# Nineteenth weight slot with refills by halves, up and hidden activations by column halves, and the last expert position by output halves onto a residual in PSUM

## The chip, the cores and the metric

The kernel runs on one core of one Trainium2 chip. Times are device microseconds (us) of one execution; the median of several executions is the metric, and lower is better. TensorE (PE) does the matmuls, VectorE (DVE), ScalarE (ACT) and GpSimd (POOL) the element-wise work, and SyncE (SP) issues most transfers from HBM.

## The reference

One transformer block on 256 tokens of width 1024, in float32. Two mixers (a gated delta rule and stick-breaking attention) are projected, gated, added and multiplied with `w_out`; then come a layer norm, a router that picks two of 16 experts for each token, the expert layer, and a second layer norm. What the change touches is the second part:

```python
x = layer_norm(DEEPNORM_ALPHA * x + mix, ln1_g[l], ln1_b[l])
combine = shared_grouped_router(x, w_router, router_bias)
h = silu(einsum('bsd,edf->bsef', x, w_gate)) * einsum('bsd,edf->bsef', x, w_up)
ffn = einsum('bsef,efd->bsd', h * combine[..., None], w_down)
x = layer_norm(DEEPNORM_ALPHA * x + ffn, ln2_g[l], ln2_b[l])
```

Each expert has `w_gate` and `w_up` of 1024 x 512 and `w_down` of 512 x 1024, 6 MiB in all, and all 16 experts are read: 96 MiB.

## The kernel before

Each engine has its own program, written out by hand, and semaphores tie them together; no scheduler moves anything. Up to about 250 us the kernel does the mixers, the first layer norm and the router. After that it works through eight expert **positions** of two experts each: six written out (positions 0 to 5), one in a loop that runs once with these inputs (position 6), and the last (position 7). The two experts of a position are e = 0 and 1. Up to 64 tokens of each are packed side by side, so a matmul of expert 0 writes PSUM rows 0 to 63 and its twin of expert 1 rows 64 to 127.

PE's program for a position (`experts`) is: gate with the first half of the 1024 inputs (`gate_or_up(0, 0)`, L1004), then `scatter(prev)`, which adds the previous position's output back to token order (L1032 with the rounded part `yh`, L1035 with the rest `yl`), then two transposes of the token selection `SEL` into bank 1 (L1053), gate with the second half, up with both halves (L1004), in odd positions and in the loop a gather of the next tokens in two parts (L970), the transposes of the hidden activations `hid` (L1065), and down in two halves of the 512 hidden rows (`down`, L1017). Gate is collected in PSUM bank 0, up in bank 1, down in banks 3 and 4 (output columns 0 to 511 and 512 to 1023).

Between these, ACT copies the transposed selection to SBUF (`SELT`, L1400), computes `silu_g` (L1405), copies the transposed hidden activations (`ht`, L1411), and rounds the output to `yh` (L1424), both output halves as soon as down is done. DVE multiplies up with `silu_g` into `hid` in one operation of 512 columns (L2024), computes `yl` (L2034), and adds the scattered output from PSUM to the running sum `r2` in four operations (L2019). `residual()` (L1941, L1943) scales `r2` at the start with two rows `lnp`, which two transfers of 512 KB each spread over all partitions.

In the last position PE scatters only after all of down (`scatter_last`, L1042). DVE then adds each of the four pieces to `r2` (L2041), takes its statistics (L1796), and finishes the norm: `norm_stats`, `centre` (L1805), `scale` (L1811), and four transfers out.

The expert weights come in 96 loads of 1 MiB, twelve to a position in the order gate, up, down. SP issues them in a fixed order into a ring of 18 slots (`RING`, `slots`); a load waits until PE has used what was in its slot (`used`), at L468. Four loads are issued early, the next fourteen as regions of the first part come free, and the others as PE uses up slots. SP's queue takes a load only when there is room, so a row of SP can be long without any wait.

Of the kernel before, what the change touches and what calls it, by code (L numbers as in the profile page):

```python
# [31 lines left out]
P = 128  # L32
D = 1024
# [25 lines left out]
RING = 18  # L59
# [65 lines left out]
def hybrid_moe_block(nc, consts, x, w_in, conv_w, dn_a_log, dn_dt_bias, dn_norm_w, p_a, p_b, w_out,  # L125
                     ln1_g, ln1_b, w_router, router_bias, w_gate, w_up, w_down, ln2_g, ln2_b, out):
    ctx = ExitStack()
    with ctx:
# [33 lines left out]
        slot_at += [R_QKV + 8 * KB, R_QKV + 16 * KB, R_SQ, R_QKV]  # L162
# [61 lines left out]
        lnp = place("lnp", [P, 2, D], R_B[3])  # L224
        lnp2 = place("lnp2", [P, 2, D], slot_at[LOADS])
# [9 lines left out]
        gbrow = place("gbrow", [P, P], R_SV + 512)  # L235
# [14 lines left out]
        yh = place("yh", [P, D], R_B[3], F32R)  # L250
        yl = place("yl", [P, D], R_B[3] + 4 * KB, F32R)
        y_last = place("y_last", [P, D], R_B[3])
        spill = place("spill", [P, 2 * 16 * 16], R_B[5])
        route = place("route", [P, 512], R_B[5] + 2 * KB)
# [45 lines left out]
        assert at[0] <= 512  # L300

        psum = ctx.enter_context(nc.psum_tensor("psum", [P, 8, 512], F32))
        bank = [psum[:, i, :] for i in range(8)]

# [3 lines left out]
        def quad(t, j):  # L308
# [9 lines left out]
        used = [sem(f"used{e}") for e in range(2)]  # L318

# [3 lines left out]
        cw_psum, cw_sb, pads = sem("cw_psum"), sem("cw_sb"), sem("pads")  # L323
        proj_a, proj_sb = sem("proj_a"), sem("proj_sb")
        ba_psum, ba_sb = sem("ba_psum"), sem("ba_sb")
# [12 lines left out]
        u0_sb, s1_sb, r1_sb, qs_sb = (sem(n) for n in ("u0_sb", "s1_sb", "r1_sb", "qs_sb"))  # L338
        vn_sb, o_psum, o_sb, osq_sb, rms_in, rms_done, on_sb = (sem(n) for n in (
            "vn_sb", "o_psum", "o_sb", "osq_sb", "rms_in", "rms_done", "on_sb"))  # L340
# [8 lines left out]

        router_psum = sem("router_psum")  # L350
        gw_sb, lgT_sb, logit_sb, lgt_sb, z0_sb, z1_sb, x1h_sb, r2_init, pick_sb = (sem(n) for n in (
            "gw_sb", "lgT_sb", "logit_sb", "lgt_sb", "z0_sb", "z1_sb", "x1h_sb", "r2_init", "pick_sb"))
# [5 lines left out]
        y_half = [sem(f"y_half{e}") for e in range(2)]  # L358
        yh_sb, yl_sb, sc_psum, sc_done = (sem(n) for n in ("yh_sb", "yl_sb", "sc_psum", "sc_done"))
# [42 lines left out]
        def slot_of(kind, prev, m):  # L402
            if kind == "fixed":
                return (LOADS * (prev + 1) + m) % RING
            return m if kind == "loop" else (LOADS + m) % RING

        def landed(eng, kind, prev, m):
            s = slot_of(kind, prev, m)
            if kind == "fixed":
                n = (LOADS * (prev + 1) + m) // RING + 1  # L410
            elif kind == "loop":
                n = prev
            else:
                n = (LOADS * (LOOP_POS + 1) + m) // RING + 1 if m < RING - LOADS else prev
            eng.wait_ge(slot_in[s], n * 16)
# [44 lines left out]
        def _(sp):  # L460
# [10 lines left out]

            def load_first(n):
                load(n, n, slice(n % 2, n % 2 + 1))
# [30 lines left out]
            def first_free(n):  # L504
                if n == 4:
                    sp.wait_ge(on_sb, 2)
                elif n == 6:
                    sp.wait_ge(halves_used, PB0 + 2)
                elif n == 7:
                    sp.wait_ge(halves_used, PA0 + 2)  # L510
                elif 8 <= n < 16:
                    sp.wait_ge(halves_used, WO0 + (n - 8) // 2 + 1)
                elif n == 16:
                    sp.wait_ge(halves_used, PRE)

            for n in range(NSLOT, LOADS * LOOP_POS):
                pos, m = n // LOADS, n % LOADS
                if n < RING:
                    first_free(n)
                else:  # L520
                    sp.wait_ge(used[m % 2], 6 * ((n - RING) // LOADS) + (n - RING) % LOADS // 2 + 1)
# [4 lines left out]
            with sp.Fori(LOOP_POS - 1, last_prev) as prev:  # L526
                pair = [sp.value_load(small_i[0:1, bass.ds((prev - (LOOP_POS - 1)) * 2 + e, 1)], min_val=0, max_val=NE - 1)
                        for e in range(2)]
                for m in range(LOADS):
                    sp.wait_ge(used[m % 2], prev * 6 + (m // 2 + 1))  # L530
                    load(slot_of("loop", prev, m), m, bass.ds(pair[m % 2], 1))
            for m in range(LOADS):
                if m < RING - LOADS:
                    n = LOADS * (LOOP_POS + 1) + m - RING
                    sp.wait_ge(used[m % 2], 6 * (n // LOADS) + n % LOADS // 2 + 1)
# [1548 lines left out]
```

## Time and profile before

| | us |
|---|---|
| median of three executions (483.62 to 485.15) | 484.67 |
| the profiled execution, its own time | 485.58 |
| its span, from the first to the last instruction | 482.5 |
| first expert matmul | 250.8 |
| last matmul of down ends | 467.27 |

The profiled execution took 0.91 us more than the median, and 3.1 us of it lie outside its span. Start times below are counted from the start of the span. A matmul in float32 leaves two records in the trace, one in the rounded format `fp32r` one; records of twin matmuls start together.

### The profile page before, as it was taken

How to read it: one execution, taken by the hardware profiler on the slowest of the kernel's cores; microseconds unless marked ns; L12 is line 12 of the kernel's file. 1: busy time of each engine (PE TensorE's matmuls, PEld its weight loads, DVE VectorE, ACT ScalarE, POOL GpSimd, SP SyncE). 2: the span in 40 equal slices, each digit the busy share in tenths (PEclk: the TensorE clock that was granted, in tenths of full speed). 3: DMA queues.
4: the chain of work that ended last, by engine and by line, in shares of the span. 5: the costliest groups of instructions: out<-in, count | busy, mean ns of one | idle time of the engine just before them, and what ended most of it. 6: DMA issues, size and time to landing. Idle time of an engine off the chain costs nothing.

```text
span 482.5 us, 7404 instructions
## 1 busy us (share of the span) xinstructions
PE 453.9 (94%) x3103; PEld 311.6 (65%) x3103; DVE 237.4 (49%) x403; ACT 178.8 (37%) x231; POOL 76.0 (16%) x46
## 2 busy tenths in 40 slices
PE   8899999999899999999999999989999999999690
PEld 5899989888898999897773346434543435353230
DVE  3589685876675634788673822303112122213017
ACT  4645578487677656633331102101210102011010
POOL 0743443141432143212000000000000000000001
PEclk9999999999999999999999999999999999999997
DMA  8955766735322433779998999999999999999942
GB/s 257 325 173 170 262 197 241 261 92 169 91 88 88 134 130 95 274 278 404 400 392 299 407 387 404 396 398 405 393 407 403 386 409 392 399 401 395 407 199 87
DMA packets 71777, 138.69 MB, mean 287 GB/s; under 512 B 4993, under 2 KB 23745, under 8 KB 71745
## 3 DMA queue, kind: packets, MB, share of 16 engines
q1 hardware_dynamic: 68272, 136.32, 77.0%
q10 hardware_dynamic: 3472, 1.91, 1.4%
q8 instruction: 24, 0.39, 0.3%
q14 instruction: 9, 0.07, 0.0%
HBM read 137.17 MB, written 1.05 MB: 286 GB/s over the span
## 4 chain that ended last, share of the span: by engine, by line
PE 79%; DMA 10%; DVE 5%; ACT 2%; issue 2%; SPq 1%; POOL 0%; DVEq 0%; ACTq 0%
PE psum L1004 20%; PE psum L555 11%; PE psum L557 10%; PE psum L556 10%; PE psum L1017 10%; DMA wexp<-in_w_gate_dram 4%; DMA wexp<-in_w_down_dram 3%; PE psum L970 3%; DMA wraw<-in_w_in_dram 3%; PE psum L1032 2%; PE psum L1035 1%; PE psum L650 1%; PE psum L633 1%; PE psum L722 1%; PE psum L1065 1%
## 5 line engine op out<-in xcount | busy, mean ns | idle before, releaser
L1004 PE MATMUL psum<-wexp,xg 128*64 128x512 f32 x512 | 113.9, 594 | 3.5 <-DMA wexp<-in_w_up_dram 2.8
L555 PE MATMUL psum<-xh,whi 128*128 128x256 f32 x288 | 83.6, 290 | 2.1 <-DVE wlo L1570 1.0
L1004 PEld LDWEIGHTS psum<-wexp,xg 128*64 128x64 f32 x512 | 37.5, 137 | 72.2 <-issue 72.2
L1443 POOL TENSOR_TENSOR wlo<-wraw,whi 128x512 fp32r<-128x512 f32 x30 | 61.7, 2057 | 127.8 <-ACT whi L1115 115.1
L556 PE MATMUL psum<-xl,whi 128*128 128x256 f32 x288 | 81.4, 283 | 0.0
L557 PE MATMUL psum<-xh,wlo 128*128 128x256 f32 x288 | 81.4, 283 | 0.0
L1500 DVE TENSOR_TENSOR wlo<-wraw,whi 128x1536 fp32r<-128x1536 f32 x28 | 54.9, 1962 | 20.9 <-ACT whi L1115 20.8
L1115 ACT CAST whi<-wraw 128x2048 fp32r<-128x2048 f32 x28 | 53.4, 1908 | 17.7 <-DMA wraw<-in_w_in_dram 16.4
L1017 PE MATMUL psum<-wexp,ht 128*64 128x512 f32 x256 | 56.9, 595 | 2.3 <-issue 1.5
L555 PEld LDWEIGHTS psum<-xh,whi 128*128 128x128 f32 x288 | 55.1, 191 | 4.3 <-issue 2.7
L556 PEld LDWEIGHTS psum<-xl,whi 128*128 128x128 f32 x288 | 55.1, 191 | 0.2 <-issue 0.2
L557 PEld LDWEIGHTS psum<-xh,wlo 128*128 128x128 f32 x288 | 55.1, 191 | 0.0
L1483 POOL TENSOR_TENSOR small<-small,cst 128x1 f32<-128x1 f32 x4 | 3.2, 789 | 250.3 <-DVE small L1802 250.3
L1017 PEld LDWEIGHTS psum<-wexp,ht 128*64 128x64 f32 x256 | 20.0, 137 | 32.8 <-issue 32.4
L2024 DVE SCALAR_TENSOR_TENSOR hid<-silu_g,small,psum 128x512 f32<-128x512 f32 x8 | 6.0, 748 | 65.6 <-PE psum L1004 65.6
L2034 DVE TENSOR_TENSOR yl<-psum,yh 128x512 fp32r<-128x512 f32 x14 | 9.6, 691 | 40.0 <-ACT yh L1424 39.8
L1424 ACT CAST yh<-psum 128x512 fp32r<-128x512 f32 x14 | 8.2, 586 | 45.0 <-PE psum L1017 45.0
L1385 ACT ACTIVATE xg<-psum,gbT 128x256 f32<-128x256 f32 (+1 forms) x20 | 8.8, 522 | 38.5 <-PE psum L970 38.5
L970 PE MATMUL psum<-SEL,x1h 128*128 128x256 f32 (+1 forms) x80 | 19.6, 287 | 0.3 <-DVE SEL L1912 0.3
L2019 DVE TENSOR_TENSOR r<-r,psum 128x512 f32<-128x512 f32 x28 | 17.3, 680 | 4.7 <-PE psum L1035 4.7
L970 PE MATMUL psum<-SEL,x1l 128*128 128x256 f32 (+1 forms) x80 | 18.9, 278 | 0.0
L1400 ACT CAST SELT<-psum 128x256 fp32r<-128x256 f32 x8 | 3.0, 373 | 39.8 <-PE psum L1053 39.8
(342 smaller groups left out, 701.9 us busy)
## 6 DMA issues: line engine op xcount, KB each, us to landing
wexp<-in_w_gate_dram SPq DMA_DIRECT2D x32, 1024.0 KB, 14.6
wexp<-in_w_up_dram SPq DMA_DIRECT2D x32, 1024.0 KB, 14.0
wexp<-in_w_down_dram SPq DMA_DIRECT2D x32, 1024.0 KB, 14.8
wraw<-in_w_in_dram SPq DMA_DIRECT2D x20, 1024.0 KB, 5.2
wraw<-in_w_out_dram SPq DMA_DIRECT2D x4, 1024.0 KB, 5.9
wraw<-in_p_b_dram SPq DMA_DIRECT2D x2, 1024.0 KB, 5.4
wraw<-in_p_a_dram SPq DMA_DIRECT2D x2, 1024.0 KB, 5.1
wraw<-in_w_in_dram SPq DMA_DIRECT2D x3, 512.0 KB, 9.0
```

Source lines behind the costliest of these rows:

```text
L555: mm(o, wh, vh, start=start, stop=False)
L556: mm(o, wh, vl, start=False, stop=False)
L557: return mm(o, wl, vh, start=False, stop=stop)
L970: last = mm(o, x1[:, t, kt * P:(kt + 1) * P], SEL[:, t, 0:n * P], start=(t == 0 and x1 is x1h), stop=(t == TT - 1 and x1 is x1l))
L1004: last = mm(bank[w][rows, :], xg[:, kt, mine], weights(kind, prev, 4 * w + 2 * h + e, 4)[:, k, :], start=(kt == 0), stop=(kt == KD - 1))
L1017: last = mm(bank[3 + o][rows, :], ht[:, k, rows], weights(kind, prev, 8 + 2 * h + e, 2)[:, kk, o * 512:(o + 1) * 512], start=(k == 0), sto ...
L1032: mm(b, SELT[:, ts], yh[:, os_], start=True, stop=False)
L1115: nc.scalar.copy(whi[:, n % NSLOT, :], raw_half(n)).then_inc(hi_done, 1)
L1443: nc.gpsimd.tensor_tensor(wlo[:, s, LO_CUT:], raw_half(n)[:, LO_CUT:], whi[:, s, LO_CUT:].bitcast(F32), ALU.subtract).then_inc(lo_pool, 1)
L1500: v.tensor_tensor(wlo[:, s, 0:LO_CUT], raw_half(n)[:, 0:LO_CUT], whi[:, s, 0:LO_CUT].bitcast(F32), ALU.subtract).then_inc(lo_vector, 1)
L2019: v.tensor_tensor(rs, rs, bank[[2, 7, 5, 6][m]], ALU.add).then_inc(sc_done, 1)
L2034: v.tensor_tensor(yl[:, os_], bank[3 + o], yh[:, os_].bitcast(F32), ALU.subtract).then_inc(yl_sb, 1)
```

## The change

- **Ring.** `RING` becomes 19; the new slot lies in a region that is free from load 6 on. Loads 15 to 20 are issued as two transfers of 512 KB. The first half of loads 19 and 20 waits only for the first two gate steps of position 0 (`early_used`).
- **Residual rows.** The two spread transfers for `lnp` go. In their place `residual_rows(0)` and `residual_rows(1)` spread the rows with eight small matmuls each into banks 3 and 4 and banks 5 and 6. The first set stands in place of 8 of 28 matmuls that keep PE busy before the router's result; the second stands in position 0 between the two gate halves.
- **Up and hid by column halves.** Up is computed as two sets of 256 columns, the first into bank 1 and the second into bank 4, and `hid` in two DVE operations, its transposes in two pairs, and `ht` in two ACT copies. Down starts on the first.
- **Scatter by halves.** `yh` and `yl` have room for one output half. The first half is scattered after gate's first half; the second half is rounded then and scattered after gate's second half. The transposes of `SEL` now stand behind that, right ahead of up.
- **Last position.** `residual(o)` multiplies the identity with `r2` into the banks in which the scatter then adds up (two matmuls ahead of each half of up). Down runs by output halves (`down_last`), the last two loads hold output columns 512 to 1023 of both experts, and the first scatter stands before the last four matmuls of down. DVE takes the statistics and centres straight from PSUM and no longer adds.

```diff
-RING = 18
+RING = 19
...
+                elif i == 0:
+                    sp.wait_ge(early_used[n - RING], 1)
...
+            def up(h):
+                for e in range(2):
+                    landed(pe, kind, prev, 4 + 2 * h + e)
+                for c_ in range(2):
+                    cs_ = slice(c_ * S, (c_ + 1) * S)
+                    for k in range(4):
+                        kt = 4 * h + k
+                        for e in range(2):
+                            last = mm(up_bank[c_][rows, 0:S], xg[:, kt, mine],
+                                      weights(kind, prev, 4 + 2 * h + e, 4)[:, k, cs_], start=(kt == 0), stop=(kt == KD - 1))
...
+            def residual_rows(i):
+                for k in range(KD):
+                    at = i * KD + k
+                    last = mm(quad(bank[3 + 2 * i + k // 4], k % 4), cst[0:2 * KD, at:at + 1].to_broadcast([2 * KD, P]),
+                              gbrow[0:2 * KD, :], start=True, stop=True)
...
-                gate_or_up(0, 0)
+                gate(0)
                 pe.wait_ge(xgb_sb, pos + 1)
+                if first:
+                    residual_rows(1)
+                else:
+                    scatter(prev, 0)
+                gate(1)
                 if not first:
-                    scatter(prev)
+                    scatter(prev, 1)
                 pe.wait_ge(cg_sb, pos + 1)
                 for t in range(TT):
                     last = tr(bank[1][:, t * P:(t + 1) * P], SEL[:, t, at_:at_ + P].bitcast(F32), ident)
                 last.then_inc(selt_psum, 1)
-                gate_or_up(0, 1)
                 pe.wait_ge(selt_sb, pos + 1)
-                gate_or_up(1, 0)
-                gate_or_up(1, 1)
+                if kind == "last":
+                    pe.wait_ge(sc_done, pos * 4)
+                    residual(0)
+                up(0)
+                if kind == "last":
+                    residual(1)
+                up(1)
...
+                pe.wait_ge(ht_sb, pos * 2 + 1)
                 if kind == "last":
-                    pe.wait_ge(sc_done, pos * 4)
-                    scatter_last()
+                    down_last(0, range(0, 2))
+                    pe.wait_ge(ht_sb, pos * 2 + 2)
+                    down_last(0, range(2, KF))
+                    down_last(1, range(0, 2))
+                    scatter_last(0)
+                    down_last(1, range(2, KF))
+                    scatter_last(1)
...
+                act.wait_ge(ht_psum, pos * 2 + 2)
+                for c_ in range(2):
+                    nc.scalar.copy(ht[:, 2 * c_:2 * c_ + 2, :], quads(bank[0])[:, 2 * c_:2 * c_ + 2, :]).then_inc(ht_sb, 1)
...
-                            v.tensor_tensor(rs, rs, bank[[5, 6, 2, 7][m]], ALU.add).then_inc(sc_done, 1)
-                            half_stats(r2[:, t, :], t, o)
+                            v.bn_stats(st[:, t, o, :], bank[[5, 6, 2, 7][m]]).then_inc(bn_sem, 1)
```

PE's order in the last position before, from the end of the scatter on (`wexp` are weight slots, `cst` holds the identity, `r` is `r2`):

```order
L1035 MATMUL psum<-yl,SELT 128x512
L1053 MATMUL psum<-cst,SEL 128x128 [waits cg_sb]
L1053 MATMUL psum<-cst,SEL 128x128
L1004 MATMUL psum<-wexp_66,xg 64x512 [waits slot_in15,slot_in14]
L1004 MATMUL psum<-wexp_67,xg 64x512
...
L1004 MATMUL psum<-wexp_68,xg 64x512 [waits slot_in17,slot_in16,selt_sb]
```

The same place now:

```order
L1125 MATMUL psum<-yl,SELT 128x512
L1172 MATMUL psum<-cst,SEL 128x128 [waits cg_sb]
L1172 MATMUL psum<-cst,SEL 128x128
L1176 ISA [waits selt_sb]
L1180 REGISTER_ALU [waits yl_sb]
L1133 MATMUL psum<-r_123,cst 128x512 [waits sc_done]
L1133 MATMUL psum<-r_123,cst 128x512
L1088 MATMUL psum<-wexp_64,xg 64x256 [waits slot_in13,slot_in12]
```

Before, the second half of gate stood between the transposes and the matmul that waits for `selt_sb`; now nothing stands between them. In the last position the first `residual` matmul waits for `sc_done` besides.

PE's order at the very end of the last position before:

```order
L1017 MATMUL psum<-wexp_57,ht 64x512
L1017 MATMUL psum<-wexp_56,ht 64x512
L1017 MATMUL psum<-wexp_57,ht 64x512
L1078 REGISTER_ALU
L1040 REGISTER_ALU [waits sc_done]
L1042 MATMUL psum<-y_last,SELT 128x512 [waits yh_sb]
L1042 MATMUL psum<-y_last,SELT 128x512
```

And now:

```order
L1148 MATMUL psum<-wexp_70,ht 64x512 x3
L1157 MATMUL psum<-y_last,SELT 128x512 [waits yh_sb]
L1157 MATMUL psum<-y_last,SELT 128x512
L431 REGISTER_ALU
L1148 MATMUL psum<-wexp_52,ht 64x512 [waits slot_in0]
L1148 MATMUL psum<-wexp_52,ht 64x512 x3
L1157 MATMUL psum<-y_last,SELT 128x512 [waits yh_sb]
L1157 MATMUL psum<-y_last,SELT 128x512
```

The first scatter has moved ahead of four matmuls of down, and those four are all that needs the load that lands last.

## Rows read from the trace of the kernel before

**Rows 1.** Stretches of the span; columns: length, busy time (instructions) by engine, PE clock, DMA share, GB/s.

```profile
253.30:256.30 3.00, 3.00 (x16) 0.93 (x14) 2.93 (x4) 0.37 (x1) 0.00 (x0) 1.00 0.31 75
257.00:463.00 206.00, 196.82 (x1012) 86.45 (x1008) 50.00 (x111) 28.83 (x61) 0.00 (x0) 1.00 1.04 399
```

**Rows 2.** Timeline of PE, positions 6 and 7; start, length, line, count, idle before and releaser.

```profile
421.89 3.65 PE L1004 MATMUL psum<-wexp,xg 128*64 128x512 f32 x16 [0.15 <-DMA wexp<-in_w_up_dram]
437.55 3.65 PE L1004 MATMUL psum<-wexp,xg 128*64 128x512 f32 x16 [0.62 <-DMA wexp<-in_w_gate_dram]
...
443.40 3.65 PE L1004 MATMUL psum<-wexp,xg 128*64 128x512 f32 x16
447.92 3.65 PE L1004 MATMUL psum<-wexp,xg 128*64 128x512 f32 x16 [0.87 <-DMA wexp<-in_w_up_dram]
453.38 3.65 PE L1004 MATMUL psum<-wexp,xg 128*64 128x512 f32 x16 [1.81 <-DMA wexp<-in_w_up_dram]
...
463.62 3.65 PE L1017 MATMUL psum<-wexp,ht 128*64 128x512 f32 x16 [0.48 <-DMA wexp<-in_w_down_dram]
```

**Rows 3.** Timeline of PE in position 2.

```profile
307.74 0.38 PE L1053 MATMUL psum<-cst,SEL 128*128 128x128 f32 x2
308.05 10.52 PE L1004 MATMUL psum<-wexp,xg 128*64 128x512 f32 x48
319.51 0.66 PE L1065 MATMUL psum<-cst,hid 128*128 128x128 f32 x4 [0.94 <-DVE hid L2024]
...
320.88 7.09 PE L1017 MATMUL psum<-wexp,ht 128*64 128x512 f32 x32 [0.39 <-issue]
```

**Rows 4.** Timeline of ACT in position 2.

```profile
308.15 0.37 ACT L1400 CAST SELT<-psum 128x256 fp32r<-128x256 f32 x1 [5.05 <-PE psum L1053]
...
320.20 0.59 ACT L1411 COPY ht<-psum 128x512 f32<-128x512 f32 x1 [7.78 <-PE psum L1065]
```

**Rows 5.** Timeline of DVE in position 2.

```profile
318.71 0.75 DVE L2024 SCALAR_TENSOR_TENSOR hid<-silu_g,small,psum 128x512 f32<-128x512 f32 x1 [7.93 <-PE psum L1004]
```

**Rows 6.** Timeline of DVE in the last position.

```profile
443.06 2.48 DVE L2019 TENSOR_TENSOR r<-r,psum 128x512 f32<-128x512 f32 x4 [4.69 <-PE psum L1035]
```

**Rows 7.** Timeline of PE's weight loads (PEld), one pair of twins a row.

```profile
308.53 0.14 PEld L1004 LDWEIGHTS psum<-wexp,xg 128*64 128x64 f32 x2 [0.28 <-issue]
308.95 0.14 PEld L1004 LDWEIGHTS psum<-wexp,xg 128*64 128x64 f32 x2 [0.28 <-issue]
```

**Rows 8.** Timeline of PE in the first part: 256-column matmuls, one record each.

```profile
195.78 0.27 PE L556 MATMUL psum<-obl,whi 128*128 128x256 f32 x1
195.89 0.28 PE L557 MATMUL psum<-obh,wlo 128*128 128x256 f32 x1
```

**Rows 9.** Timeline of PE: eight 128-column float32 records, and the last scatter.

```profile
191.45 1.05 PE L858 MATMUL psum<-VN,QKT 128*128 128x128 f32 x8
...
467.20 3.70 PE L1042 MATMUL psum<-y_last,SELT 128*128 128x512 f32 x8
```

**Rows 10.** Timeline of ACT at the end of down.

```profile
467.37 0.59 ACT L1424 COPY y_last<-psum 128x512 f32<-128x512 f32 x1 [1.11 <-PE psum L1017]
```

**Rows 11.** Timeline of DVE in the last 14 us.

```profile
468.37 0.69 DVE L2041 TENSOR_TENSOR r<-r,psum 128x512 f32<-128x512 f32 x1 [10.31 <-PE psum L1042]
...
471.72 0.70 DVE L1796 BATCH_NORM_STATS2 small<-r 128x6 f32<-128x512 f32 x1
...
472.79 0.69 DVE L2041 TENSOR_TENSOR r<-r,psum 128x512 f32<-128x512 f32 x1
473.51 0.69 DVE L1796 BATCH_NORM_STATS2 small<-r 128x6 f32<-128x512 f32 x1
...
474.63 1.27 DVE L1805 SCALAR_TENSOR_TENSOR r<-r,small,lnp 128x1024 f32<-128x1024 f32 x1
475.94 1.41 DVE L1811 SCALAR_TENSOR_TENSOR r<-r,small,lnp 128x512 f32<-128x512 f32 x2
```

More of the change, by code:

```diff
@@ L994, in experts, with gate @@
                 at_, n = gather_at(kind, prev), gathers(kind, prev)
-                def gate_or_up(w, h):
+                first = kind == "fixed" and prev < 0
+                def gate(h):
                     for e in range(2):
-                        landed(pe, kind, prev, 4 * w + 2 * h + e)
+                        landed(pe, kind, prev, 2 * h + e)
                     for k in range(4):
@@ L1037, in scatter_last, with scatter @@
-                def scatter_last():
-                    for o in range(2):
-                        pe.wait_ge(yh_sb, pos * 2 + (o + 1))
-                        for t in range(TT):
-                            mm(bank[[5, 6, 2, 7][2 * o + t]], SELT[:, t * P:(t + 1) * P].bitcast(F32),
-                               y_last[:, o * 512:(o + 1) * 512], start=True, stop=True).then_inc(sc_psum, 1)
-                first = kind == "fixed" and prev < 0
+                def scatter(before, o):
+                    places = [(bank[[2, 7, 5, 6][2 * o + t]], slice(t * P, (t + 1) * P)) for t in range(TT)]
+                    pe.wait_ge(yh_sb, before * 2 + (o + 1))
+                    for b, ts in places:
+                        mm(b, SELT[:, ts], yh[:, :], start=True, stop=False)
+                    pe.wait_ge(yl_sb, before * 2 + (o + 1))
+                    for b, ts in places:
+                        mm(b, SELT[:, ts], yl[:, :], start=False, stop=True).then_inc(sc_psum, 1)
@@ L1046, in experts, with scatter_last @@
+                def scatter_last(o):
+                    pe.wait_ge(yh_sb, pos * 2 + (o + 1))
+                    for t in range(TT):
+                        mm(last_place(t, o), SELT[:, t * P:(t + 1) * P].bitcast(F32), y_last[:, o * 512:(o + 1) * 512],
+                           start=False, stop=True).then_inc(sc_psum, 1)
                 pe.wait_ge(xga_sb, pos + 1)
-                gate_or_up(0, 0)
+                gate(0)
                 pe.wait_ge(xgb_sb, pos + 1)
+                if first:
+                    residual_rows(1)
+                else:
+                    scatter(prev, 0)
@@ L1398, in experts @@
                 first = kind == "fixed" and prev < 0
+                if not first:
+                    for e in range(2):
+                        act.wait_ge(used[e], pos * 6)
+                    act.wait_ge(sc_psum, prev * 4 + 2)
+                    nc.scalar.copy(yh[:, :], bank[4]).then_inc(yh_sb, 1)
                 act.wait_ge(selt_psum, pos + 1)
```

309 lines of the change are left out of this document (197 added, 112 removed).

## The prediction

> **What bounds the kernel now.** I read the stretches first, to see which resource is full, and then the timelines of PE, ACT and DVE, to see who waits for whom. After 257 us the transfers are full: DMA share 1.04, 399 GB/s, up to 463 us [rows 1]. A load of 1.049 MB then takes 1.049/0.399 = 2.63 us. PE is nearly full as well. A position takes PE 26 to 28 us, twelve loads take 31.5 us, so PE eats up the lead that the ring gave the transfers, and catches up only at the end. PE waits for a load five times, all in positions 6 and 7: 0.15, 0.62, 0.87, 1.81 and 0.48 us, 3.93 us together [rows 2]. The last of these ends at 463.62, when the last load has landed; sixteen records of down, two scatters and a long row of DVE work follow [rows 2, 9, 11].
>
> So the kernel changes its limit near 437 us: PE before that, the transfers after it, DVE from 468.37 on. Whatever is added to PE before 437 us costs its full length, until it has eaten the 3.93 us of waits. All five blocks after a wait show 3.65 us, where three blocks in a row take 10.52 [rows 2, 3]: (10.52 - 3.65)/2 = 3.43 in a run, 0.22 for draining and starting again. The five waits are thus worth 3.93 + 5 x 0.22 = 5.0 us to PE, and that is all that earlier loads can give it.
>
> **Ring and refills.** The ring is full at about 253.3 us, and for 3.0 us only 75 GB/s flow [rows 1]: 3.0 x (1 - 75/399) = 2.4 us of transfer time lost. One more slot is 2.6 us of transfer, so the gap nearly closes and every later load lands some 2.4 us sooner; the refills by halves start it a little earlier still. Its worth is the 5.0 us above, if PE comes as early as before. It will come later, as follows.
>
> **PE up to the last position.**
> (a) The transposes of `SEL` now stand right ahead of the wait for their copy. Before, ACT took that copy from 308.15 for 0.37, to 308.52, behind 3.43 us of gate [rows 4, 3]. PE restarts 0.09 after a copy of ACT (320.20 + 0.59 = 320.79, PE at 320.88) [rows 3, 4], so at 308.61 where it went on at 308.05: +0.56 us in each of positions 0 to 6, **+3.9**.
> (b) `residual_rows(1)` stands between the gate halves of position 0, where PE has nothing to wait for. Eight float32 matmuls are 16 records of 128 columns; eight such took 1.05, less 0.27 for the last one's length 0.78 for seven intervals [rows 9], so 0.11 each: **+1.8**. `residual_rows(0)` takes the place of 8 idle matmuls ahead of a result that PE waits for anyway; I cost it at nothing, and if that cover is short, at the 0.9 by which 1.8 exceeds 8 x 0.11.
> (c) `hid` and `ht`. In position 2 up ends at 318.57 and down starts at 320.88, 2.31 us later [rows 3]. Now the first half of `hid` is ready when up ends. The second starts 0.14 after it (as at 318.71 before) and takes some 0.44, between 0.75 for 512 columns [rows 5] and half of that; two transposes take 0.38, the first `ht` copy, of 256 columns, 0.37 as `SELT` did, and 0.05, 0.03 and 0.09 pass between these [rows 3, 4]. Down starts 1.50 after up: 0.81 saved. This holds in positions 0, 2, 4 and 7, which have no gather to fill the wait: **-3.2**.
> (d) Up has 32 pairs of records of 256 columns where it had 16 of 512. Weight loads of a pair take 0.14 of the 0.43 between two pairs [rows 7], so they still fit into 0.21. The pair's 0.429 is 2 x 512 columns at the granted clock of 1.00, its 2.4 GHz level, plus 3 ns, so sixteen more starts cost 0.04 a position, **+0.3** over eight. The bound on the other side: single 256-column records start 0.11 to 0.12 apart [rows 8], up to 12 ns over 256/2.4; 32 x 12 ns = 0.38 a position, less nothing, +3.1 in all. I take the first, since it is the same line with the same shape of weights.
> The Trainium skill says the same of (d) in its page "TensorE: Matmul & The Clock Gate", section "Wait — 56ns, not 53.3ns?": a warm matmul costs its columns over the clock and a fixed 2.5 ns. By that rule the term is the small one, by the rows of the first part the large one.
>
> **PE in the last position.**
> (e) `residual` is four matmuls, eight records of 128x512 by 128 columns. The scatter's eight such took 3.70 with the last one's 0.59, so 0.444 apart [rows 9]: **+3.55**.
> (f) The first of them waits for all four adds to `r2`. DVE does them from 443.06 to 445.54, as soon as the scatter of the second half is there [rows 6]; PE went on at 443.40 [rows 2] and would now at 445.63: **+2.2**. The wait for `SELT` lies inside it. DVE's order is the second output half first, so the halved scatter doesn't help. Behind this wait stands all of up, hid and down, and nothing else of PE.
> (g) `scatter_last(0)` now stands before the last four matmuls of down: 4 x 0.444 = **+1.8**.
> (h) The five waits for loads go, if PE comes late enough: **-5.0**. By (a) to (d) PE reaches position 7 some 3.6 us later than it could before, at 439.9, and up's first half about 453.3, its second 458.5, down's last part past 470. Those loads landed at 447.9, 453.4 and 463.6 [rows 2], even without the new slot.
> Sum: 3.9 + 1.8 - 3.2 + 0.3 + 3.55 + 2.2 + 1.8 - 5.0 = +5.3, so down ends at 472.6 where it ended at 467.27.
>
> **The tail.** Before: 482.5 - 467.27 = 15.2 us. Now, after down: the copy of `y_last` to 0.69 (467.37 + 0.59 = 467.96) [rows 10], 0.08 to the matmul, 1.17 from its start to DVE's (467.20 to 468.37) [rows 9, 11]: 1.9. Statistics and aggregates of the first token tile 1.07 (471.72 to 472.79), then from the last statistics to the end as before, 482.5 - 473.51 = 9.0 [rows 11], plus 0.3 because centring in two pieces costs 1.41 where one took 1.27. Together 12.3: **-2.9**.
>
> Net +5.3 - 2.9 = **+2.4 us**: a span of 484.9, and 488.0 for an execution like the profiled one, which ran 0.9 above the median. The forecast is 484.67 + 2.4 = **487.1 us**.
>
> **Rivals.**
> *Faster: the transfers still set the end.* If (a) to (g) lay beside other work, PE would be waiting for the last load, which lands at 463.62 - 2.4 = 461.2. Only four matmuls then remain, 4 x 0.43 + 0.2 = 1.9, and the tail of 12.3: span 475.4, median 477.6. For it speaks that DMA is full for 206 us and that four of the five waits are in the last position; against it that it needs PE to reach the last part of down 9 us before my sum. It decides if PE gets there by 461. Chance 0.09.
> *Within 0.3%: the added pieces are cheap.* `residual_rows(1)` at the 0.9 of eight single records, the `SELT` wait at its bare 0.37 copy, `residual` at one record each, half of (e): -0.9 - 1.3 - 1.8 = -4.0, 483.1; half of that gives 485.1. Chance 0.16.
> *Slower still: halved matmuls cost what rows 8 show.* +2.8 on (d): 489.9. For it: more weight loads for the same columns. Against it: they take 0.14 of 0.21. Chance 0.13.
> *The ring does not do what it says:* halved loads and the in-order queue leave new gaps, so that PE waits again. Up to the 5.0 of (h), some 489 to 491. The queue is full long before its need, as PE is late. Chance 0.04.
> My own case holds 0.58.
>
> **The numbers.** The range goes from 484.7, which takes 0.6 of the cheap case's 4.0 off, to the price of the dear one, 489.9; it leaves out the faster case and the ends of the others. A measurement tells about 0.3% (1.45 us) from no change: slower is above 486.12. Slower: 0.58 + 0.13 + 0.04, less 0.01 for the low edge of my own case, 0.74. Within: that 0.01 and 0.15 of the cheap case, 0.16. Faster: 0.09 and the last 0.01 of the cheap case, 0.10.
>
> **What would show it.** (a) PE idle before up in each position, about 0.5 us, released by ACT's `SELT`. (b) 1.8 us of small matmuls in position 0. (c) Down 1.5 us after up in even positions. (d) Half of up in 3.45 us. (e, f) PE idle about 2 us for DVE's `r2` in the last position, then twice 1.8 us with the identity. (h) No wait for a load after position 0. Tail: 12.3 us from the end of down. The forecast fails if PE still waits for loads late in position 7, or if a half of up takes 3.8 us.

## The result: 491.5 us, slower by 1.2%

| | before | after |
|---|---|---|
| median of the runs of one comparison (four each) | 484.18 | 491.48 |
| lowest to highest | 483.62 to 485.15 | 489.76 to 491.63 |
| the profiled execution, its own time | 485.58 | 491.55 |
| its span | 482.5 | 489.7 |
| first expert matmul | 250.64 | 250.24 |
| last matmul of down ends | 467.27 | 477.58 |
| from there to the end of the span | 15.2 | 12.1 |

The ratio is 1.0119, 95% interval 1.0082 to 1.0157; the two medians alone give 1.015, inside that interval. (The first expert matmul of the kernel before starts at 250.64 in its timeline; the 250.8 ahead of the prediction is off by 0.16.) The direction of the forecast was right and most of its terms were too, but the time lies above its range: +7.3 us by the medians where I had +2.4. The span grew by 7.2, and the span is what I account for.

### The profile after

From the page of the changed kernel, the busy time of the engines and the chain that ended last. Of the page of before, the same lines read PE 453.9 (94%) and, in the chain, PE 79% and DMA 10%.

```profile
PE 465.4 (95%) x3391; PEld 331.4 (68%) x3391; DVE 236.2 (48%) x409; ACT 178.5 (36%) x239; POOL 74.4 (15%) x46
...
PE 89%; DVE 4%; ACT 3%; DMA 1%; issue 1%; SPq 0%; POOL 0%; DVEq 0%; ACTq 0%
```

The end hangs on PE alone now: transfers have all but left the chain. PE's waits, added up over the execution (engine, line waited for: us in total, times, longest), hold none for a load of expert weights:

```profile
PE psum L1088 <- ACT SELT L1537: 3.5, 7, 0.8
PE psum L1133 <- DVE r L2169: 2.1, 1, 2.1
```

Stretches of the span, columns as in [rows 1]:

```profile
253.00:256.00 3.00, 3.00 (x24) 2.05 (x20) 1.29 (x3) 0.00 (x0) 0.00 (x0) 1.00 1.05 408
...
454.00:456.00 2.00, 1.90 (x4) 0.82 (x4) 0.04 (x1) 0.00 (x0) 0.00 (x0) 0.74 1.05 409
456.00:458.00 2.00, 2.00 (x8) 0.65 (x8) 0.00 (x0) 0.00 (x0) 0.00 (x0) 0.50 1.06 413
458.00:460.00 2.00, 2.00 (x20) 1.30 (x18) 0.00 (x0) 0.00 (x0) 0.00 (x0) 0.90 1.04 412
...
462.00:464.00 2.00, 2.00 (x11) 0.80 (x11) 0.00 (x0) 0.00 (x0) 0.00 (x0) 1.00 0.18 72
```

The gap that the ring was to close is closed: where 75 GB/s flowed at 253 us [rows 1], 408 do now. Two shorter gaps stand behind it, though: taken by single microseconds the rate falls to 209 and 274 GB/s from 260 to 262 us, and to 180 and 303 from 266 to 268. From 252 to 276 us the mean is 380 GB/s where it was 351, worth 1.7 us of transfer and not 2.4. The loads of expert weights have landed soon after 462 us; PE needs the last of them at 475.64. The three rows in the middle hold a surprise: after 454 us the granted clock of TensorE falls to 0.50, its 1.2 GHz level, and comes back at about 459.

PE in position 2, the place of [rows 3]:

```profile
304.73 3.61 PE L1070 MATMUL psum<-wexp,xg 128*64 128x512 f32 x16
308.27 0.73 PE L1122 MATMUL psum<-yh,SELT 128*128 128x512 f32 x2
308.84 0.63 PE L1125 MATMUL psum<-yl,SELT 128*128 128x512 f32 x2
309.40 3.65 PE L1070 MATMUL psum<-wexp,xg 128*64 128x512 f32 x16
312.99 0.74 PE L1122 MATMUL psum<-yh,SELT 128*128 128x512 f32 x2
313.57 0.63 PE L1125 MATMUL psum<-yl,SELT 128*128 128x512 f32 x2
314.03 0.38 PE L1172 MATMUL psum<-cst,SEL 128*128 128x128 f32 x2
314.87 7.13 PE L1088 MATMUL psum<-wexp,xg 128*64 128x256 f32 x64 [0.46 <-ACT SELT L1537]
...
323.58 7.09 PE L1109 MATMUL psum<-wexp,ht 128*64 128x512 f32 x32
```

Two things stand here. The wait for `SELT` that (a) foresaw is there, 0.46 us, and down starts 323.58 - (314.87 + 7.13) = 1.58 after up where (c) had 1.50. But the two halves of gate and the scatter, the same instructions as before in another order, take 314.03 - 304.73 = 9.30 us. Before they took 307.74 - 302.21 = 5.53, and 3.43 for the second half of gate behind the transposes: 8.96. The order alone costs **0.34 us**. From the start of the position to that of the next it is 25.77 where it was 25.56; in positions 1 and 3 it is 28.8 where it was 27.9. In position 6 the wait for `SELT` is longer, 0.75 us.

PE in the last position, the place of the last four rows of [rows 2]:

```profile
442.29 3.61 PE L1070 MATMUL psum<-wexp,xg 128*64 128x512 f32 x16
...
451.60 0.38 PE L1172 MATMUL psum<-cst,SEL 128*128 128x128 f32 x2
454.10 2.95 PE L1133 MATMUL psum<-r,cst 128*128 128x512 f32 x4 [2.12 <-DVE r L2169]
456.98 4.36 PE L1088 MATMUL psum<-wexp,xg 128*64 128x256 f32 x32
461.26 1.99 PE L1133 MATMUL psum<-r,cst 128*128 128x512 f32 x4
463.17 3.67 PE L1088 MATMUL psum<-wexp,xg 128*64 128x256 f32 x32
...
473.73 1.98 PE L1157 MATMUL psum<-y_last,SELT 128*128 128x512 f32 x4
475.64 1.94 PE L1148 MATMUL psum<-wexp,ht 128*64 128x512 f32 x8
```

The wait for DVE's adds is 2.12 us. Right behind it the four records of the residual, from their start to the next row, take 2.88, and the half of up 4.28; the same pair of rows at the full clock takes 1.91 and 3.61. The low clock costs 0.97 + 0.67 = **1.64 us**.

DVE in the last position, the place of [rows 6] and of the last row of [rows 11]:

```profile
451.57 2.48 DVE L2169 TENSOR_TENSOR r<-r,psum 128x512 f32<-128x512 f32 x4 [3.18 <-PE psum L1125]
...
485.91 1.41 DVE L1949 SCALAR_TENSOR_TENSOR r<-r,small,lnp 128x512 f32<-128x512 f32 x2
```

The adds start when the second half of the scatter is there, as before; now the residual waits for them with nothing in between. The last scaling ends 9.7 us after down, and the span 12.1, forecast 12.3.

### The profile page after: what moved, and what is told of

It is laid out like the page before. It is cut to its first block, busy times and chain, and to the rows that moved or that the text cites. A ratio compares the mean times of both kernels' runs of the same rounds, so it can differ in the third digit from the quotient of the medians.

```text
span 489.7 us, 8036 instructions
## 1 busy us (share of the span) xinstructions
PE 465.4 (95%) x3391; PEld 331.4 (68%) x3391; DVE 236.2 (48%) x409; ACT 178.5 (36%) x239; POOL 74.4 (15%) x46
## 4 chain that ended last, share of the span: by engine, by line
PE 89%; DVE 4%; ACT 3%; DMA 1%; issue 1%; SPq 0%; POOL 0%; DVEq 0%; ACTq 0%
PE psum L1088 12%; PE psum L1070 11%; PE psum L610 11%; PE psum L611 11%; PE psum L612 11%; PE psum L1109 10%; PE psum L1035 4%; PE psum L1122 2%; DMA wraw<-in_w_in_dram 1%; PE psum L1148 1%; PE psum L1125 1%; PE psum L705 1%; PE psum L1133 1%; PE psum L688 1%; PE psum L618 1%
## 5 line engine op out<-in xcount | busy, mean ns | idle before, releaser
L1088 PE MATMUL psum<-wexp,xg 128*64 128x256 f32 x512 | 57.9, 384 | 3.5 <-ACT SELT L1537 3.5
L1070 PE MATMUL psum<-wexp,xg 128*64 128x512 f32 x256 | 58.1, 596 | 0.0
L1088 PEld LDWEIGHTS psum<-wexp,xg 128*64 128x64 f32 x512 | 37.2, 138 | 24.1 <-ACT SELT L1537 4.2
L1109 PE MATMUL psum<-wexp,ht 128*64 128x512 f32 x224 | 49.6, 594 | 0.4 <-issue 0.2
L1621 POOL TENSOR_TENSOR small<-small,cst 128x1 f32<-128x1 f32 x4 | 2.2, 545 | 259.2 <-DVE small L1940 259.2
L1070 PEld LDWEIGHTS psum<-wexp,xg 128*64 128x64 f32 x256 | 18.1, 137 | 33.6 <-issue 33.5
L1109 PEld LDWEIGHTS psum<-wexp,ht 128*64 128x64 f32 x224 | 16.3, 137 | 27.8 <-issue 27.4
L2179 DVE SCALAR_TENSOR_TENSOR hid<-silu_g,small,psum 128x256 f32<-128x256 f32 x16 | 7.7, 480 | 45.3 <-PE psum L1088 45.3
```

What stands on the lines that cost most here:

```text
L1070: last = mm(bank[0][rows, :], xg[:, kt, mine], weights(kind, prev, 2 * h + e, 4)[:, k, :], start=(kt == 0), stop=(kt == KD - 1))
L1088: last = mm(up_bank[c_][rows, 0:S], xg[:, kt, mine], weights(kind, prev, 4 + 2 * h + e, 4)[:, k, cs_], start=(kt == 0), stop=(kt == KD - 1))
L1109: last = mm(bank[3 + o][rows, :], ht[:, k, rows], weights(kind, prev, 8 + 2 * h + e, 2)[:, kk, o * 512:(o + 1) * 512], start=(k == 0), sto ...
```

## The experiments

Each interval is that of the ratio to the kernel before, run on the same chip.

### 1. The residual behind up

```diff
-                if kind == "last":
-                    pe.wait_ge(sc_done, pos * 4)
-                    residual(0)
                 up(0)
-                if kind == "last":
-                    residual(1)
                 up(1)
+                if kind == "last":
+                    pe.wait_ge(sc_done, pos * 4)
+                    residual(0)
+                    residual(1)
```

> The changed kernel with both residual steps (the identity matmuls of r2) moved behind the second half of up in the last position, so that PE no longer waits for DVE's adds ahead of up. Theory A, that PE's clock fell because PE stood still for 2.1 us there: the wait of 2.1 us goes, the slow stretch behind it (about 2.0 us of loss at a granted clock of 0.65) goes, the SELT wait of 0.45 us shows again, and the hid wait of 0.3 us is covered: 491.5 - 4.0 = 487.5 us, and four identity records take 1.9 us, not 2.95. Rival B, that the identity matmuls are slow by themselves (their operand r2 is being written or read by DVE at the same time): only 1.9 us less, 489.6 us, and slow records stay.

Measured 490.37 us (ratio 1.0138, 1.0114 to 1.0161). The last position of its trace:

```profile
454.74 7.13 PE L1088 MATMUL psum<-wexp,xg 128*64 128x256 f32 x64 [0.65 <-ACT SELT L1536]
461.80 3.70 PE L1133 MATMUL psum<-r,cst 128*128 128x512 f32 x8
```

The wait for the adds is gone, and so is the low clock behind it: eight residual records take 3.70. From the start of the position (444.43) to the end of down (475.55) it is 31.1 us, where the changed kernel needs 35.3. The local gain of 4.2 is close to the 4.0 expected. Of it 1.64 is the clock and 2.12 - 0.65 the wait, since the wait for `SELT` shows again; the rest is the residual in one block and the wait for `hid` that it covers. The whole kernel hardly shows the gain: the median is 1.1 lower, and the ratio to the kernel before is no lower at all (1.0138 against 1.0119). In this trace the low clock lies at 240 to 250 us, granted 0.76 and 0.90, and the experts start at 252.42 instead of 250.24. So the gain in the last position is shown; where the clock falls is not tied to this wait alone.

### 2. The wait filled

```diff
                 if kind == "last":
+                    keep_clock(17, weights=tril_r, moving=sums_r[:, :], b=bank[3])
                     pe.wait_ge(sc_done, pos * 4)
                     residual(0)
```

> The changed kernel with 17 matmuls on unused data (256 columns, 0.12 us each, 2.0 us in all, written to a bank that nobody reads) ahead of the wait for DVE's adds in the last position; they compute nothing that is used. The adds end when they did, so the place costs the same time. Theory A (clock fell for want of work): the granted clock stays at 1.00, four identity records take 1.9 us and up's first half 3.6 us: 491.5 - 2.0 = 489.5 us. Rival B (the identity matmuls are slow by themselves): no gain, 491.5 us, records as slow as before.

Measured 491.63 us (1.0150, 1.0123 to 1.0177). The same place in its trace:

```profile
454.08 2.28 PE L618 MATMUL psum<-sums_r 128*128 128x256 f32 x17 [0.54 <-ACT SELT L1538]
456.20 1.88 PE L1133 MATMUL psum<-r,cst 128*128 128x512 f32 x4
458.01 3.67 PE L1088 MATMUL psum<-wexp,xg 128*64 128x256 f32 x32
```

The clock holds at this place: residual records and up take their full-speed times. But the filling starts only behind the wait for `SELT` and so costs about 0.5 itself, and the granted clock is now low at 120 to 130 us (0.79, 0.87), with the experts starting at 251.86. The total is the rival's, its reason is not: it expected slow records, and they are fast.

### 3. No residual matmuls

DVE adds as before; the wait for its adds stands ahead of the last scatter.

```diff
-                    residual(0)
...
-                    residual(1)
...
+                    pe.wait_ge(sc_done, pos * 4)
                     scatter_last(0)
...
-                            v.bn_stats(st[:, t, o, :], bank[[5, 6, 2, 7][m]]).then_inc(bn_sem, 1)
+                            v.tensor_tensor(rs, rs, bank[[5, 6, 2, 7][m]], ALU.add).then_inc(sc_done, 1)
+                            half_stats(r2[:, t, :], t, o)
```

> The changed kernel without the residual in PSUM: no identity matmuls in the last position, DVE adds the scattered pieces to r2 and takes statistics of r2 as in the kernel before; down by output halves stays. My sum: PE saves the wait 2.1, the slow clock 2.0 and the 3.7 us of eight identity records, and gets the SELT wait of 0.45 back: down ends 7.3 us sooner, at about 470.2; DVE's end is 1.3 us longer: 491.5 - 6.0 = 485.5 us. Rival, that the residual in PSUM pays for itself because DVE's adds would stand in the chain one by one (four times 0.65 and their waits): 487 us or more.

Measured 487.06 us over ten runs (1.0057, 1.0030 to 1.0085), 4.4 below the changed kernel where 6.0 were expected. In its trace the last position takes 28.15 to the end of down, 7.1 less than with the residual: 3.82 of matmuls (two rows of 1.91), 2.12 - 0.65 of wait, since the wait for `SELT` shows again, and 1.64 of clock, 6.9 together; most of the rest is up in one run instead of two halves (7.06 against 7.22). The tail is 13.3 instead of 12.1. The residual on PE thus buys 1.2 us of tail for 5.3 of PE, clock apart. The ten runs fall into groups by their mean clock: 485.4 to 486.4 us at 0.992 and 0.993, 487.0 to 487.3 at 0.988, 489.5 and 491.0 at 0.982. The median lies in the second group.

### 4. Two buffers for `SELT`

The transposes of `SEL` stand ahead of gate's second half again, in positions 0 to 5, and write a buffer that the scatter isn't reading.

```diff
+        SELT2 = place("SELT2", [P, S], region(KB), F32R)
...
                     scatter(prev, 0)
+                if kind == "fixed":
+                    selection()
                 gate(1)
```

> The changed kernel with a second 1 KB buffer for the transposed selection, used in turn in positions 0 to 5, so that the transposes of SEL and ACT's copy stand ahead of gate's second half again there; positions 6 and 7 are left as they are. My sum: the wait of about 0.45 us goes in six positions, 491.5 - 2.7 = 488.8 us. Rival, that PE then runs into the transfers and gives it back as waits for loads: no gain, 491 us, with waits for loads in positions 6 and 7.

Measured 488.99 us (1.0109, 1.0083 to 1.0135). Its trace in position 2 and in the last one:

```profile
313.43 7.13 PE L1089 MATMUL psum<-wexp,xg 128*64 128x256 f32 x64
...
450.98 1.98 PE L1143 MATMUL psum<-r,cst 128*128 128x512 f32 x4 [2.12 <-DVE r L2180]
```

The clock there, column before the last but one:

```profile
450.00:455.00 5.00, 4.02 (x24) 2.13 (x26) 0.93 (x2) 0.00 (x0) 0.00 (x0) 1.00 1.05 402
```

Up starts without a wait in position 2, and the position takes 25.22 where it took 25.77, so the wait is worth 0.55, as (a) had it (0.56). And in the last position the same wait of 2.12 us is followed by the full clock and by residual records of 1.98: the records are not slow by themselves, and the wait doesn't always bring the clock down.

### 5 and 6. One more full-width matmul, in two places

Twin matmuls write 64 rows each, the scatter and the transposes all 128. To price the change between the two, one idle matmul of full width is put between the halves of up, where it forces a change there and back, and then right behind the second scatter, where its neighbours are full-width anyway (positions 1 to 7 both times).

```diff
                     residual(1)
+                if not first:
+                    keep_clock(1, weights=tril_r, moving=sums_r[:, :], b=bank[3])
                 up(1)
```

> The changed kernel with one more matmul in every position but the first, on unused data (full width, 256 columns, 0.12 us by itself, to a bank nobody reads then), between the two halves of up, where PE otherwise goes from one pair of 64-row matmuls to the next. It computes nothing that is used. Theory S, that changing between twin 64-row matmuls and full-width ones costs time by itself: positions 2 and 4 (25.76 us from down's end to down's end) and 3 (28.79) grow by 0.12 + 0.25 to 0.4 us each. Rival (only the matmul's own time is added): 0.12 us each.

```profile
319.55 3.67 PE L1088 MATMUL psum<-wexp,xg 128*64 128x256 f32 x32 [0.46 <-ACT SELT L1539]
323.16 0.38 PE L618 MATMUL psum<-sums_r 128*128 128x256 f32 x1
323.47 3.67 PE L1088 MATMUL psum<-wexp,xg 128*64 128x256 f32 x32
...
461.05 3.49 PE L1133 MATMUL psum<-r,cst 128*128 128x512 f32 x4 [2.12 <-DVE r L2171]
```

```diff
                     scatter(prev, 1)
+                    keep_clock(1, weights=tril_r, moving=sums_r[:, :], b=bank[3])
```

> The same extra matmul in every position but the first, but right behind the second scatter, where PE is at full width already: no change between widths is added. Theory S and its rival both expect 0.12 us a position (25.88 and 28.91 us); what the run with the matmul between the halves of up shows above this one is the price of one change there and back.

```profile
317.67 0.28 PE L618 MATMUL psum<-sums_r 128*128 128x256 f32 x1
317.79 0.38 PE L1173 MATMUL psum<-cst,SEL 128*128 128x128 f32 x2
...
458.38 3.09 PE L1133 MATMUL psum<-r,cst 128*128 128x512 f32 x4 [2.00 <-DVE r L2170]
```

Position 2 takes 26.24 and 25.88 us against 25.77 in the changed kernel: the matmul costs 0.47 between twins and 0.11 among its like. Over positions 1 to 5 the two traces differ by 0.34, 0.36, 0.28, 0.35 and 0.32. The change there and back is worth **0.33 us** on the mean, and the split scatter showed 0.34. The Trainium skill states a rule for it in "TensorEngine Tiling (Array Packing)", section "Key Properties": changing the tiling mode drains the engine. The traces agree as far as they go: a change costs time, some 0.17 us each way on the mean.

The two single times, 498.57 and 495.83 us, carry several stretches of low clock and decide nothing. One of these stretches matters for the clock: in both traces it lies behind the wait for DVE's adds in the last position (the last row of each block), and the four residual records take 3.49 and 3.09 us, not 1.98.

### 7. Experiments 3 and 4 together

```diff
+                if kind == "fixed":
+                    selection()
                 gate(1)
...
-                    residual(0)
...
-                    residual(1)
```

> The changed kernel with both edits that paid: a second buffer for the transposed selection in positions 0 to 5, and no residual matmuls in the last position. If both act on PE's path alone they add up: 487.1 - 2.7 = 484.4 us, about the kernel before. Rival, that PE now meets the transfers again: 486 us and waits for loads in position 7.

Measured 484.30 us over ten runs (0.9991, 0.9970 to 1.0012), as expected: the terms add up, and without the two waits and the residual the change is level with before.

### 8. The kernel before, with the halves alone

Ring of 18, scatter, spread rows and residual as before; up, `hid`, `ht` and the last down in halves.

```diff
-                gate_or_up(1, 0)
-                gate_or_up(1, 1)
+                up(0)
+                up(1)
...
-                down(0)
-                down(1)
+                if kind == "last":
+                    down_last(0, range(0, 2))
...
+                    scatter_last(0)
+                    down_last(1, range(2, KF))
+                    scatter_last(1)
```

> The kernel before (18 slots, whole yh and yl, scatter in one piece, lnp from HBM) with only two parts of the change: up, hid and ht by column halves, and the last position's down by output halves, without residual matmuls. PE then has more slack than before, the loads land when they did: the pair for output columns 0 to 511 at 458.5. From there 3.5 of down, 1.7 of down, 1.9 of the first scatter and 1.9 of down put the end of down at 467.6, and the tail of 13.3 us that the run without residual matmuls showed ends the span at 480.9, 1.6 us sooner than before: median 483.0 us. Rival, that the last position's finer pieces win nothing because the loads set all of it: within 0.3% of 484.5.

Measured 484.28 us over twelve runs (0.9998, 0.9982 to 1.0014): the rival. PE's waits for loads in positions 6 and 7 come to 6.78 us, 2.85 more than the 3.93 of before. Three of them:

```profile
438.90 3.65 PE L1020 MATMUL psum<-wexp,xg 128*64 128x512 f32 x16 [1.78 <-DMA wexp<-in_w_gate_dram]
...
449.12 3.67 PE L1035 MATMUL psum<-wexp,xg 128*64 128x256 f32 x32 [0.72 <-DMA wexp<-in_w_up_dram]
454.54 3.67 PE L1035 MATMUL psum<-wexp,xg 128*64 128x256 f32 x32 [1.75 <-DMA wexp<-in_w_up_dram]
```

In [rows 2] these three waits are 0.62, 0.87 and 1.81, and they end at 437.55, 447.92 and 453.38. So in this trace the loads are there 1.2 to 1.4 us later than in that of before, where I expected them at the same time; why stays open. With 18 slots the halves alone are worth nothing: what PE gains, it waits.

### 9. The changed kernel, with loads that wait as in a ring of 18

```diff
-                    if n < RING:
+                    if n < 18:
                         first_free(n)
-                    elif i == 0:
-                        sp.wait_ge(early_used[n - RING], 1)
                     else:
-                        released(n - RING)
+                        released(n - 18)
```

> The changed kernel, but each load waits as if the ring still had 18 slots, so the extra slot and the refills by halves bring nothing, and all the rest of the change is as it is. Theory: PE sets the end everywhere after 257 us and the last loads, which landed at 461.3 in the changed kernel and are needed at 475.6, land some 2.5 us later without anyone waiting for them: 491.5, unchanged, and still no wait for a load after position 0 but perhaps one in position 1. Rival: the ring's lead is what keeps the waits for loads away; without it PE waits again for about the 2.4 us of the gap: 493.9.

```profile
253.00:256.00 3.00, 3.00 (x18) 1.39 (x15) 2.51 (x3) 0.00 (x0) 0.00 (x0) 1.00 0.40 153
...
464.00:466.00 2.00, 2.00 (x22) 1.35 (x20) 0.48 (x1) 0.00 (x0) 0.00 (x0) 1.00 0.66 269
```

Measured 492.37 us (1.0159, 1.0113 to 1.0205), its runs from 491.19 to 493.49. The four runs by themselves can't tell 491.5 from the rival's 493.9; the trace can. The gap at 253 us is back, the last loads land some 3.5 us later (1.2 of that because the experts start at 251.49 here), and no wait for a load appears. From the first expert matmul to the end of down it is 225.7 us, and in the changed kernel 227.3, of which 1.64 is the low clock that is missing here behind the same wait of 2.12 us. The rest is equal: in the changed kernel the ring and the refills bring nothing, since PE is late for every load.

### 10. The scatter in one piece again

`yh` holds both halves, `yl` lies in the places of `silu_g` and `ht`, which are dead then; all else is the changed kernel.

```diff
                     scatter(prev, 0)
+                    scatter(prev, 1)
-                gate(1)
-                if not first:
-                    scatter(prev, 1)
...
                 last.then_inc(selt_psum, 1)
+                gate(1)
                 pe.wait_ge(selt_sb, pos + 1)
```

> The changed kernel with the scatter in one piece again: both halves and the transposes of SEL stand between the two halves of gate as before the change (yl lies in the places of silu_g and ht). Theory: each change between twin matmuls of 64 rows and full-width ones costs PE, 0.33 us there and back, so position lengths fall by 0.35 (one such pair less) and by 0.55 (the wait for SELT hidden by gate), 24.9 us in even positions and 27.9 in odd ones; in the last position the second half of gate also covers DVE's adds, so the 2.12 us wait ahead of the residual goes: 491.5 - 7 x 0.35 - 6 x 0.55 - 2.1 = 483.6, less 1.8 where no slow clock follows. Rival: the 0.35 belongs to something else than the changes of width (the rounding of the second half, say, or the place of the transposes) and stays: 486.1, lengths 25.2 and 28.2.

Measured **482.83 us** over ten runs (0.9952, 0.9925 to 0.9979), faster than before. Position 2 and the last one:

```profile
305.11 3.61 PE L1070 MATMUL psum<-wexp,xg 128*64 128x512 f32 x16
...
310.92 3.65 PE L1070 MATMUL psum<-wexp,xg 128*64 128x512 f32 x16
314.40 7.08 PE L1088 MATMUL psum<-wexp,xg 128*64 128x256 f32 x64
...
443.72 3.65 PE L1070 MATMUL psum<-wexp,xg 128*64 128x512 f32 x16
447.31 1.98 PE L1133 MATMUL psum<-r,cst 128*128 128x512 f32 x4
```

The next position starts at 329.98, so this one takes 24.87: 0.90 less than in the changed kernel, 0.34 for the change of width and 0.55 for `SELT`, the 24.9 that was expected. The median lies between the 483.6 expected with a stretch of low clock and the 481.8 without one; in this trace such a stretch lies at 240 to 250 us (0.83). In the last position gate's second half covers DVE's adds, and the residual waits for nothing. One order of PE caused both the waits and the changes of width.

### 11. And without the residual matmuls

The edits of experiments 10 and 3 together:

```diff
                     scatter(prev, 0)
+                    scatter(prev, 1)
...
-                    residual(0)
...
-                    residual(1)
```

> As the run before it, and without the residual matmuls: DVE adds as in the kernel before. It keeps the ring of 19, the halves of up and hid, and the last down by output halves. Theory: eight records less (3.55) and 1.2 more from the end of down to the end: 483.6 - 2.35 = 481.3, with the last load landing at 461.3 and needed at about 464, so no wait for a load; faster than the kernel before. Rival: the loads set the end again, PE waits for them and little is won: 482.5 to 484. If the 0.35 a position stays, 483.7.

Measured **482.12 us** over twelve runs (0.9944, 0.9920 to 0.9968), 2.5 below before and the lowest median of all, though its interval overlaps that of experiment 10. The expectation was 481.3 with no wait for a load; the loads came in again:

```profile
447.14 3.67 PE L1088 MATMUL psum<-wexp,xg 128*64 128x256 f32 x32 [0.82 <-DMA wexp<-in_w_up_dram]
452.47 3.67 PE L1088 MATMUL psum<-wexp,xg 128*64 128x256 f32 x32 [1.66 <-DMA wexp<-in_w_up_dram]
```

I had looked at the last load only; those of up in the last position are needed first.

### 12. The same with loads that wait as in a ring of 18

```diff
-                        released(n - RING)
+                        released(n - 18)
```

> The run with the scatter in one piece and no residual matmuls (482.12), but with each load waiting as if the ring had 18 slots. There PE waited for two loads of up in the last position (0.82 and 1.66 us), so unlike in the changed kernel the transfers take part in setting the end. Theory: the gap at 253 us is back, the loads of the last position land some 2.4 us later, and PE waits that much longer: 484.5, about level with the kernel before. Rival: as in the changed kernel the ring brings nothing: 482.1.

```profile
449.72 3.67 PE L1087 MATMUL psum<-wexp,xg 128*64 128x256 f32 x32 [1.77 <-DMA wexp<-in_w_up_dram]
455.03 3.67 PE L1087 MATMUL psum<-wexp,xg 128*64 128x256 f32 x32 [1.64 <-DMA wexp<-in_w_up_dram]
```

Measured 484.70 us over twelve runs (0.9986, 0.9966 to 1.0006), level with before. That is 2.6 above experiment 11 by the medians and 2.0 by the ratios. Both loads of up come some 2.6 us later, and down ends 2.6 later. The slot and its refills are worth 2.0 to 2.6 us here, and nothing in experiment 9: it pays as far as PE is early enough to wait for a load.

## Why the prediction missed

**What held.** PE eats the waits for loads and then sets the end (h): no wait for a load is left, and experiment 9 shows how far PE is from one. (a) 0.55 a position against 0.56, save in position 6. (b) `residual_rows(1)` runs from 253.81 to 255.78, 1.97 against 1.8, with part of a change of width in it. (c) down 1.58 after up against 1.50. (d) Up takes 7.13 where two blocks of full width take 3.65 + 3.43 = 7.08: +0.05 a position against +0.04, so the rival of dear half-width matmuls falls. (f) 2.12 against 2.2. The tail 12.1 against 12.3. The faster rival, transfers still at the end, needed PE 9 us earlier and falls with (h). So does that of cheap pieces, since each piece had its full price. The rival of a ring that leaves gaps was right on the gaps, at 260 and 266 us, and wrong on PE, which waits for none of them. One reading under (h) was loose: the row at 443.40 in [rows 2] shows 3.65 us without a wait ahead of it. The 0.22 lies at the end of the row ahead of a wait, where nothing overlaps its last record; the sum of 5.0 stays the same.

**The step that failed: the sum "+5.3, so down ends at 472.6".** It ends at 477.58, 4.98 later, and two terms are missing from the sum.

The first is in the words on the scatter by halves, which I gave no price at all, because the same matmuls run in another order. Each full-width group put between twins costs a change there and back, 0.34 us; and (e) and (g) priced the residual and the moved scatter by their records alone. The change adds one in each of positions 0 to 7 (in position 0 it is `residual_rows(1)` between the halves of gate), and two more in the last, for the second residual between the halves of up and for the scatter between the parts of down: ten, **3.4 us**. Experiments 5 and 6 measured the price by itself, and experiment 10 took seven of the ten back at the price expected; the other three are counted at the same price. The trace of before shows a part of it, in two rows of PE in position 2 that I had not read:

```profile
302.21 3.63 PE L1004 MATMUL psum<-wexp,xg 128*64 128x512 f32 x16
305.77 0.73 PE L1032 MATMUL psum<-yh,SELT 128*128 128x512 f32 x2
```

Gate's first half takes 3.56 us up to the scatter, and not the 3.43 of a block among its like.

The second is the clock: **1.64 us** in the profiled execution, behind the wait of (f). I priced that wait at its length. Together 5.0, against 4.98 missing. What is left cancels to within 0.3: (a) took 0.3 more in position 6 and (c) 0.08 more in each of four positions, and the experts started 0.4 earlier.

The clock's term is not fixed as the first is. In one of the changed kernel's four executions the mean granted clock was 0.995, not 0.991 or 0.992, and it took 489.76 us, 1.7 less. That one lies inside the forecast range by 0.1 us, so the changes of width alone bring the time to the edge of the range. Five traces have the wait of 2.0 to 2.1 us for DVE's adds with PE idle: behind it the clock fell in those of the changed kernel and of experiments 5 and 6, and held in those of 4 and 9. The nine traces without it (before, 1 to 3, 7, 8, 10 to 12) show 1.00 from 255 us to the end of down. Three of five against none of nine suggests that the wait has a part in it; it doesn't decide it alone, and what else does stays open. The kernel before isn't free of low clock either: its runs at a mean of 0.992 have a median span of 481.6 us, and those at 0.987 one of 483.3.

**Where the gain went.** The parts that help do help: the halves take 0.7 us off each even position, the ring closes its gap, the tail is 3 us shorter (1.9 of it because one scatter now stands ahead of the end of down). But the halves without the slot bring nothing (experiment 8), and with the scatter in one piece the slot pays only because PE then comes early enough to wait (11 and 12). The slot without the halves was not run. The split scatter adds 0.9 us a position to PE (0.34 and 0.55) and takes the gain away.

## What to carry to other kernels

Give an order its own price: on PE a full-width group between twins of 64 rows costs 0.34 us here, for one matmul as for half a scatter. And a producer moved right ahead of its consumer exposes the round trip through the other engine (0.55), every time round the loop. When two resources are both nearly full, price a relief of one by how long the other still waits for it: the same slot was worth 0 in one order and 2.0 to 2.6 us in another. And leave room in the range for a stretch of low clock: on PE's path it cost 1.6 us here, in some executions and not in others.

## What was unexpected of the hardware

A change from twins of 64 rows to full-width matmuls and back costs 0.28 to 0.36 us (experiments 5 and 6). The granted clock fell from 1.00 to 0.50 behind one wait of 2.12 us in the profile of the changed kernel, fell behind the same wait in experiments 5 and 6, and stayed at 1.00 behind it in 4 and 9. In the profiles of experiments 2 and 9 it was low at 120 to 130 us, in those of 1, 5, 6, 7 and 10 between 240 and 251. And a slot more or less at 253 us still showed 200 us later: without it both loads of up in the last position were there 2.6 us later (experiments 11 and 12).
